# Decoder step with experts: five of nine embedding projections moved into the router, and the gather issued ahead of the scatter

## The diff under test

Five projections (tiles 8, 7, 6, 5, 4) run in the router, before, between and after its products. ScalarE copies each from PSUM to a side buffer and issues a store to scratch rows behind those of the experts; the rows are loaded into `prj[4]` to `prj[8]` after the experts. The transposes of tile 0 now stand behind the four projections that are left. In the expert loop GpSimd issues the gather of expert t+3 before it waits for the result of expert t-1 and scatters it. The inputs of the early projections are loaded earlier, `gfin` and those of the others later. Some semaphores are merged.

```diff
+KEPT = 4
+        def early_rows(n):
+            return rows(a["yrows"], 2 * NT + 1 + n)
...
# SyncE
             sp.wait_ge(og_rdy, NT)
+            sp.dma_start(wproj[0][0], a["w_proj"][:, 0, 0:512]).then_inc(pT_in, 16)
+            for n in range(KEPT, NT - 3):
+                sp.dma_start(pT[n], a["pT"][n]).then_inc(pT_in, 16)
             load_gu(0, 0, 0)
...
             load_gu(2, 0, 2)
             load_gu(3, 1, 3)
+            sp.wait_ge(pj_io, 16 * (NT - KEPT))
+            sp.dma_start(gfin, a["g_final"].to_broadcast([P, D])).then_inc(pw_in, 16)
+            for n in range(KEPT):
+                sp.dma_start(pT[n], a["pT"][n]).then_inc(pT_in, 16)
...
             for n in range(4):
                 load_y(n, n % 2)
+            for n in range(KEPT, NT):
+                sp.wait_ge(wl_lo, KC + n)
+                sp.dma_start(prj[n], early_rows(n)).then_inc(pj_io, 16)
...
# GpSimd
-            def expert_io(t, s):
+            def gather_ahead(t, s):
                 pl.wait_ge(xgT_ps, t + 2)
                 gather(t + 3, 1 - s, ids[:, t + 3:t + 4])
+
+            def scatter_done(t, s):
                 if t == 0:
                     pl.wait_ge(idy_rdy, 1)
                 pl.wait_ge(y_a, t + 1)
...
-            for t in range(NE - 1):
-                expert_io(t, t % 2)
+            gather_ahead(0, 0)
+            for t in range(1, NE - 1):
+                gather_ahead(t, t % 2)
+                scatter_done(t - 1, 1 - t % 2)
+            scatter_done(NE - 2, 0)
...
# ScalarE
+            def proj_early(i):
+
+                act.wait_ge(pr_ps, i + 1)
+                if i >= 2:
+                    act.wait_ge(pj_io, 32 * (i // 2))
+                act.activation(flat_side[i % 2].rearrange("p (a b) -> p a b", b=512),
+                               psum[:, 3 + 2 * (i % 2):5 + 2 * (i % 2), :], ACT.Copy).then_inc(pr_sb, 1)
+                act.wait_ge(pr_sb, i + 1)
+                act.dma_start(early_rows(NT - 1 - i), flat_side[i % 2]).then_inc(pj_io, 16)
...
-            for t in range(2):
-                for q in range(QS):
-                    split_gu(t, t, q)
+            proj_early(0)
+            split_gu(0, 0, 0)
+            split_gu(0, 0, 1)
+            proj_early(1)
+            for q in range(2, QS):
+                split_gu(0, 0, q)
+            proj_early(2)
+            split_gu(1, 1, 0)
+            split_gu(1, 1, 1)
+            proj_early(3)
+            for q in range(2, QS):
+                split_gu(1, 1, q)
             act.wait_ge(ids_ps, 1)
+            proj_early(4)
             xgT_out(0, 0)
...
-            for n in range(3):
+            for n in range(KEPT):
                 split_gate(2 * n)
                 split_gate(2 * n + 1)
-                proj_out(n)
-            for n in range(3, 5):
-                split_gate(n + 3)
-                proj_out(n)
+                if n < KEPT - 1:
+                    proj_out(n)
             h_square3(0, 0)
-            proj_out(5)
-            proj_out(6)
+            proj_out(KEPT - 1)
             x3T_out(0, 0)
-            proj_out(7)
             h_square3(1, 1)
-            proj_out(8)
...
# TensorE
+            project_early(0, [0])
             turn_xn2(NT - 1, 0)
             route(NT - 1, 0)
+            project_early(0, [1])
+            project_early(1, [0, 1])
 
 
             pe.wait_ge(M_rdy, 1)
             pe.matmul(psum[:, 0, 0:NT * NE], upper16[:], Msum, start=True, stop=True)
             pe.matmul(psum[:, 1, 0:NT * NE], ones16[:], Msum, start=True, stop=True).then_inc(rk_ps, 1)
+            project_early(2, [0, 1])
+            project_early(3, [0, 1])
...
             x.then_inc(ids_ps, 1)
+            project_early(4, [0, 1])
...
-            for n in range(NT):
+            for n in range(KEPT):
                 project_p(n)
-                if n == 6:
-                    turn_x3(0, 0)
+            turn_x3(0, 0)
```

More of the change, by code:

```diff
@@ L395, in bass_decoder_step @@
         ln_x = sem("ln_x")
-        ln_sub = sem("ln_sub")
         cT_rdy = sem("cT_rdy")
@@ L400, in bass_decoder_step @@
         wl_lo = sem("wl_lo")
-        g2_in = sem("g2_in")
         osq_rdy = sem("osq_rdy")
@@ L421, in bass_decoder_step @@
         rt = sem("rt")
-        ge_rdy = sem("ge_rdy")
-        gd_rdy = sem("gd_rdy")
         ev_rdy = sem("ev_rdy")
@@ L471, in bass_decoder_step @@
         std4_rdy = sem("std4_rdy")
+        pj_io = sem("pj_io")
         rst4_rdy = sem("rst4_rdy")
@@ L573, in _ @@
             sp.wait_ge(xs_rdy, NT)
-            sp.dma_start(g1[:], a["g_ffn"].to_broadcast([P, D])).then_inc(g2_in, 16)
+            sp.dma_start(g1[:], a["g_ffn"].to_broadcast([P, D])).then_inc(g1_in, 16)
             sp.wait_ge(z_chunk, 2)
@@ L643, in _ @@
             load_dn(1, 1, 1)
-            sp.dma_start(gfin, a["g_final"].to_broadcast([P, D])).then_inc(pw_in, 16)
             sp.dma_start(g1[:], a["g_ple"].to_broadcast([P, D])).then_inc(pw_in, 16)
@@ L648, in _ @@
                 sp.dma_start(wple[k], a["w_ple"][:, k]).then_inc(wple_in, 16)
-            sp.dma_start(wproj[0][0], a["w_proj"][:, 0, 0:512]).then_inc(pT_in, 16)
-            for n in range(NT - 3):
-                sp.dma_start(pT[n], a["pT"][n]).then_inc(pT_in, 16)
             load_gu(2, 0, 2)
             load_gu(3, 1, 3)
+            sp.wait_ge(pj_io, 16 * (NT - KEPT))
+            sp.dma_start(gfin, a["g_final"].to_broadcast([P, D])).then_inc(pw_in, 16)
+            for n in range(KEPT):
+                sp.dma_start(pT[n], a["pT"][n]).then_inc(pT_in, 16)
             def expert_io(t, s):
@@ L1095, in _ @@
             for b, (first, end) in enumerate(BLOCKS):
-                act.wait_ge(ln_x, b + 1)
+                act.wait_ge(ln_x, 2 * b + 2)
                 for c in range(CC):
@@ L1128, in _ @@
             xn2T_out(NT - 1, 0)
-            act.wait_ge(gd_rdy, 1)
-            act.activation(gsc, gd, ACT.Exp).then_inc(ge_rdy, 1)
             act.wait_ge(dv_rdy, 1)
+            act.activation(gsc, gd, ACT.Exp).then_inc(ev_rdy, 1)
+            act.wait_ge(dv_rdy, 2)
             act.activation(one["ev"], one["dv"], ACT.Exp).then_inc(ev_rdy, 1)
             warm(ACT.Silu, 2)
+            def proj_early(i):
[6 more added lines that the diff above has]
+                act.dma_start(early_rows(NT - 1 - i), flat_side[i % 2]).then_inc(pj_io, 16)
             def split_gu(t, s, q):
@@ L1248, in proj_out @@
             def proj_out(n):
-                act.wait_ge(pr_ps, n + 1)
+                act.wait_ge(pr_ps, NT - KEPT + n + 1)
                 if n >= 3:
@@ L1517, in scale_channels @@
                 over = [v[:, first:end].unsqueeze(1).to_broadcast([P, CC, end - first]) for v in (mean, rstdb)]
-                dve.tensor_tensor(cT[:, :, first:end], cT[:, :, first:end], over[0], ALU.subtract).then_inc(ln_sub, 1)
-                dve.wait_ge(ln_sub, b + 1)
+                dve.tensor_tensor(cT[:, :, first:end], cT[:, :, first:end], over[0], ALU.subtract).then_inc(ln_x, 1)
+                dve.wait_ge(ln_x, 2 * b + 1)
                 dve.tensor_tensor(cT[:, :, first:end], cT[:, :, first:end], over[1], ALU.mult).then_inc(ln_x, 1)
@@ L1572, in _ @@
             dve.memset(h[NS:P, NT - 1, :], 0.0)
-            dve.wait_ge(g2_in, 16)
+            dve.wait_ge(g1_in, 48)
             def mix(n, j):
@@ L1625, in _ @@
             step(dve.tensor_tensor(ohg, gsc, over(one["gm"], G), ALU.is_equal))
-            dve.tensor_tensor(gd, gl, over(one["gmax"], G), ALU.subtract).then_inc(gd_rdy, 1)
+            dve.tensor_tensor(gd, gl, over(one["gmax"], G), ALU.subtract).then_inc(dv_rdy, 1)
             gsel = prod[:, 0:NT, :].rearrange("p n (g e) -> p n g e", e=E)
@@ L1700, in _ @@
             step(dve.tensor_copy(plan[:, EXTRA + 2:EXTRA + 3], inc[:, NE - 1:NE]))
-            dve.wait_ge(ge_rdy, 1)
+            dve.wait_ge(ev_rdy, 1)
             step(dve.tensor_reduce(one["gsum"], gsc, AX, ALU.add))
@@ L1704, in _ @@
             step(dve.reciprocal(one["gw"], one["gsum"]))
-            dve.wait_ge(ev_rdy, 1)
+            dve.wait_ge(ev_rdy, 2)
             step(dve.tensor_scalar(one["gm"], one["ev"], 1.0, None, ALU.add))
@@ L1804, in mixed @@
                 dve.wait_ge(sg_rdy, n + 1)
-                dve.wait_ge(pr_sb, n + 1)
+                if n < KEPT:
+                    dve.wait_ge(pr_sb, NT - KEPT + n + 1)
+                else:
+                    dve.wait_ge(pj_io, 32 * (NT - KEPT))
                 dve.tensor_tensor(mixd[j], mixd[j], prj[n], ALU.mult).then_inc(mix_rdy, 1)
@@ L2195, in _, with project_early @@
             tiles(pe, mix)
+            def project_early(i, halves_of):
+                if not i:
+                    pe.wait_ge(pT_in, 16 * (2 * PC + NT - KEPT))
+                if i >= 2 and 0 in halves_of:
+                    pe.wait_ge(pr_sb, i - 1)
+                for half in halves_of:
+                    for k in range(PC):
+                        x = pe.matmul(psum[:, 3 + 2 * (i % 2) + half, :], pT[NT - 1 - i][:, k, :], wproj[k][half],
```

(9 more changed lines are left out.)

## The computation

```python
xn = rmsnorm(h, g_ffn)
h = h + hier_moe(xn, ...)        # 32 SwiGLU experts, FF 256; top group, then top 2 in it
xn = rmsnorm(h, g_ple)
h = h + sigmoid(xn @ w_ple_gate) * (p_l @ w_ple_proj)   # p_l: 256 wide, given as input
y = rmsnorm(h, g_final)
```

## Baseline

| what | before |
|---|---|
| timed, three executions | 1014.34, 1009.64, 1014.2 us; median 1014.2 |
| profiled execution, its own time | 1009.94 us |
| span of its profile | 1008.1 us |
| busy: PE, DVE, ACT, POOL | 91%, 70%, 49%, 20% |
| granted TensorE clock over the span | 0.965 |
| granted clock, slices of 453 to 504 us, in tenths | 6, 5 (nearly all others 8 or 9) |
| DMA, mean over the span | 191 GB/s |
| DMA, slices of 529 to 857 us | 288 to 392 GB/s |

### Profiler output for the unedited kernel

One profiled execution on the slowest core, in us unless ns is written; L12 is line 12 of the kernel. 1 busy time (PEld: TensorE's weight loads), 2 busy tenths in 40 slices (PEclk: granted clock), 3 DMA queues, 4 the chain that ended last, 5 costly groups with the idle time before them and its releaser, 6 DMA issues.

```text
span 1008.1 us, 13887 instructions
## 1 busy us (share of the span) xinstructions
PE 919.8 (91%) x4855; PEld 495.8 (49%) x4855; DVE 705.1 (70%) x846; ACT 489.7 (49%) x774; POOL 203.4 (20%) x197
## 2 busy tenths in 40 slices
PE   3999889999997889993299999999999999999995
PEld 2666545555554445552144555544444445445442
DVE  6689987898856644436867677676767667457774
ACT  5533043343437533324056556565556546446775
POOL 3000184990000211110111222212121223100000
PEclk9999989999999899996599999999999999999998
DMA  8346191001005222218579999999999987722421
GB/s 287 110 140 176 25 62 43 1 1 43 1 1 170 95 84 84 83 58 334 191 268 392 391 379 339 344 380 363 372 357 356 356 295 288 274 85 70 159 105 63
DMA packets 57444, 192.17 MB, mean 191 GB/s; under 512 B 19820, under 2 KB 25656, under 8 KB 42680
## 3 DMA queue, kind: packets, MB, share of 16 engines
q1 hardware_dynamic: 46104, 172.62, 49.2%
q0 software_dynamic: 11296, 18.98, 5.2%
HBM read 182.47 MB, written 31.10 MB: 212 GB/s over the span
## 4 chain that ended last, share of the span: by engine, by line
PE 67%; DVE 16%; DMA 8%; issue 5%; ACT 3%; POOL 1%; SPq 0%; DVEq 0%; POOLq 0%; ACTq 0%
PE psum L2224 14%; PE psum L2242 9%; PE psum L1909 9%; PE psum L2300 8%; PE psum L2114 8%; DVE arena L1333 7%; DMA arena<-xn,ids 6%; PE psum L2211 4%; PE psum L2290 3%; PE psum L2176 2%; DVE arena L1359 1%; PE psum L1869 1%; PE psum L1940 1%; DMA arena<-in_x 1%; PE psum L2167 1%
## 5 line engine op out<-in xcount | busy, mean ns | idle before, releaser
L2224 PE MATMUL psum<-arena 128*128 128x512 f16 x888 | 201.0, 383 | 4.4 <-DVE arena L1691 4.4
L1687 DVE TENSOR_TENSOR arena<-arena 128x1024 f16<-128x1024 f32 x148 | 174.3, 1218 | 2.6 <-ACT arena L1141 2.6
L1333 DVE SCALAR_TENSOR_TENSOR arena<-arena,wc 128x1024 f32<-128x1024 f32 x120 | 164.9, 1374 | 3.3
L1141 ACT ACTIVATE arena<-arena 128x1024 f16<-128x1024 f32 x148 | 147.2, 1048 | 0.0
L2224 PEld LDWEIGHTS psum<-arena 128*128 128x128 f16 x888 | 87.5, 99 | 104.0 <-DVE arena L1691 5.0
L2242 PE MATMUL psum<-arena 128*128 128x512 f32 x296 | 133.2, 593 | 1.2 <-DVE arena L1725 1.2
L1909 PE MATMUL psum<-arena 128*128 128x512 f16 x504 | 115.2, 386 | 0.0
L1869 PE MATMUL psum<-arena 128*128 128x384 f16 (+1 forms) x576 | 91.3, 321 | 0.8 <-DVE arena L1299 0.8
L2114 PE MATMUL psum<-arena 128*128 128x512 f16 x384 | 88.8, 389 | 3.1 <-DVE arena L1511 1.6
L2300 PE MATMUL psum<-arena 128*128 128x512 f16 x384 | 84.3, 379 | 0.0
L809 POOL DMA_INDIRECT yrows<-arena,idy x31 | 35.1, 1131 | 238.7 <-DVE arena L1725 231.1
(11 more groups left out here) (300 smaller groups left out, 1167.6 us busy)
## 6 DMA issues: line engine op xcount, KB each, us to landing
arena<-in_w_gu SPq DMA_DIRECT2D x74, 1024.0 KB, 8.8
arena<-in_w_dn SPq DMA_DIRECT2D x37, 1024.0 KB, 7.0
arena<-yrows SPq DMA_DIRECT2D x18, 512.0 KB, 4.7
side<-in_w_tok SPq DMA_DIRECT2D x16, 388.0 KB, 3.6
arena<-in_x SPq DMA_DIRECT2D x9, 512.0 KB, 4.7
xn<-arena SPq DMA_DIRECT2D x9, 512.0 KB, 2.9
out_y<-arena SPq DMA_DIRECT2D x9, 512.0 KB, 3.0
arena<-in_w_cv SPq DMA_DIRECT2D x4, 1024.0 KB, 7.4
```

Source lines behind the costliest of these rows:

```text
L1141: act.activation(wsp[s][0][:, part], wgu[s][:, part], ACT.Copy).then_inc(ws_hi, 1)
L1333: dve.scalar_tensor_tensor(acc, src, w[:, k:k + 1], acc, ALU.mult, ALU.add).then_inc(conv, 1)
L1687: dve.tensor_tensor(wsp[s][1][:, part], wgu[s][:, part], wsp[s][0][:, part], ALU.subtract).then_inc(ws_lo, 1)
L2224: x = pe.matmul(psum[:, 2 + s, :], xgT[s][w][:, k, :], wsp[s][m][:, k, :], start=k + w + m == 0, stop=k == KC - 1 and w == 1)
```

## On the chip

The kernel now needs 1.3% less time.

The kernel after takes 999.53 us in the median of four executions (995.82, 1001.42, 997.97, 1001.09), the kernel before 1012.52 beside it (1009.64 to 1014.34). The ratio is 0.987, with a 95% interval of 0.9827 to 0.9913: 13 us faster, somewhere between 9 and 17.5 (1.3%, between 0.9% and 1.7%). The profiled executions were 1009.94 us before (span 1008.1) and 995.82 us after (span 994.0).

What follows compares the result with a forecast made beforehand. TensorE was taken to bound the kernel in both stretches that matter most. 1014.2 us less 7.5 (tail), 1 (router) and 4 (gather) is 1001.7; with part of the spread recovered, 999.5, range 993 to 1005.

Steps and rivals of the forecast that it cites:

- recovered spread: Timed median against profiled execution, 4 us apart: part may be the gather's wait; recovering it takes 1001.7 to 999.5 us.
- The tail: After the last expert: 17.2 us of projections leave, gate product starts 10 us earlier, lower clock returns 2 to 3; net 7.5.
- The gather: In the expert loop: gathers issued behind a scatter lose 3.9 us; issuing some 7 us earlier removes it all; 4 taken.
- The rival: Expert loop, gather changed alone: weight traffic holds the loop, not issue order; stretch stays at 366 us or more; no chance given.
- The router: In the router: projections fit into TensorE's idle gaps, busier gaps may keep the clock up, saving 1 to 2 us; 1 taken.
- The reloads: After the experts: scratch reloads are needed only from the fifth tile on, so they should be hidden; no size given.

## Review

### Why the prediction was right in its total, and where terms were wrong

**What made the kernel faster** is two gains of about equal size that add up. The gather issued ahead of the scatter, alone, took the kernel from 1013.4 to 1006.3 us (7.1 us, between 4.3 and 9.6); the five projections moved, alone, to 1007.1 (6.3 us, between 2.4 and 7.8); both gave 13.0. The forecast was 999.5 us in a range of 993 to 1005, and 999.53 was measured. That the two agree so closely is luck: the forecast took 14.7 us off a median of 1014.2, the measured gain is 13.0 us from a median of 1012.5. For the moved projections it counted 8.5 us (7.5 in the tail, 1 in the router) where they alone gave 6.3, and for the gather 4 where it alone gave 7.1; the 2.2 us that it took off as recovered spread made up most of what the gather's term lacked.

**The tail: right.** The forecast said that 17.2 us of projections leave, but that the gate product then waits for combining, norm and copies of tile 0, so that 10 us are gained and not 17, of which 2 to 3 go to a lower clock: 7.5 net. The profile shows a start 9.4 us earlier (22.5 us after the start of the first projection, 31.9 before), and a first gate product of 7.41 us where it was 5.18. Net, the stretch from the last down product to the second transposes fell from 40.6 to 33.5 us. With five projections left at the end and not four, that stretch is 31.8 us: the fifth projection would only have filled an idle wait, and the wait costs clock. The mean granted clock over the transposes and the first gate product is 0.63 with four and 0.86 with five; over the first gate product of the kernel before it is 1.00. The 1.6 us are the transposes (1.97 against 1.09 us) and the gate product (7.41 against 6.67). The Trainium skill, "TensorE: Matmul & The Clock Gate", Part 1, says that the throttled state is the default and that activity releases it; the trace agrees: after 4.21 us without work the transposes took 1.97 us, after 0.78 us only 1.09.

**The gather: right mechanism, the size was too small.** Eleven experts of the profiled execution took 110.68 us, 10.06 each and not 9.71; the forecast took from this a term of 4 us. With the gather put ahead and nothing else changed the kernel gained 7.1 us, and 4 lies just outside the interval of 4.3 to 9.6. In the profile with the moved projections but the old order, the loop took 369.7 us, against 366.5 in the profile of before and 362.5 to 363.4 in four profiles with the new order: what the late gather costs differs by execution, some 4 us in the one and some 7 in the other. The step that was mis-sized is that one execution stood for all. The margin makes such a difference plausible: 10.5 us between issue and need, for a transfer that took 9.9 us in the median and 11.35 where it was late. What lengthens a gather in one execution and not in another is not shown. The forecast allowed for this only as "part of the spread" of the timed runs. The rival, that weight traffic would hold the loop anyway, fell: with the gather alone changed the loop took 362.5 us, and in the kernel after TensorE was busy without a break from 525 to 790 us while 371 and then 373 GB/s were moved. The Trainium skill, "DMA: Bandwidth & Descriptors", Queues, rings and completion order, says that each DMA engine takes turns between the queues it has work for; that fits a gather of some 10 us while the DMA is over 95% busy, though no run took the weights' traffic away.

**The router: wrong.** The forecast gave 1 us of gain, since a busier TensorE would keep its clock. The clock did rise (granted 0.50 to 0.81 from 475 to 500 us), and the last logits came 10.6 us after the eighth tile's transposes and not 12.3. But VectorE's routing steps also wait for the last store of `xn2`, which now stood behind 0.5 MB more of loads and landed 8.54 us after its issue. For a fair comparison the profiles have to be paired, since the stretch ahead of the router takes some 447 us in two of the six and some 453 in the others, whatever the kernel. In the pair at 447 us the store landed in 8.54 us with these loads and in 6.0 without them (only the gather changed); among those at 453 us it took 7.34 with them (7.32 with 0.4 MB of them) and 4.5 in the kernel before. In both kernels without the loads it was there before the logits, and nothing waited for it. The routing steps began 14.7 us after the eighth tile's transposes, where they had begun at 12.5. The router takes 47.5 to 49.0 us in three profiles with early projections and 47.4 and 47.8 in two without: no gain, perhaps a loss of 1 us. With the 1 MB load of the first down weights issued behind that store, the store lands in 5.78 us and the router takes 46.0. The step that failed is that only TensorE was looked at in the router, and not the queue ahead of the store. The first two gate products of the experts also stayed slow (7.03 and 7.04 us, as before), with TensorE idle for 2.49 and 1.88 us ahead of them. The idle time alone does not set their length: after the same two gaps they took 8.23 and 5.36 us in the profile with the gather alone changed.

**The reloads: right.** The early projections go to memory and come back after the experts; these reloads were held to be hidden, and the stretch in which they are used, from the second transposes of the tail to the end, takes 101.0 us as before.

**Spread.** The two profiles differ by 14.1 us, close to the medians, but by other parts: 5.6 us of it lie ahead of the router, where profiles of the same code differ as much (447.8 and 452.6 us), and the profiled execution of before had one of the cheaper loops. Half of the 5.6 is again clock: 24 products near 138 us took 8.12 us in the profile of before and 5.29 in that of after (mean granted clock from 100 to 150 us 0.93 and 0.97).

### What to carry to other kernels

When work is moved away from the engine that sets the end, follow the chain that is uncovered, and move only as much as it leaves room for: here the last of five projections bought nothing in the tail (33.5 us with it moved, 31.8 without) and cost clock. In an in-order issuing engine, put the request whose buffer is free first and the one that waits for a result second; compare the time from issue to need with the time from issue to landing, since a margin of 0.6 us in the median was a loss in both profiles that had it, 4 us in the one and 7 in the other. New loads ahead of a store in one queue delay whoever waits for the store: 0.5 MB of them added some 2.5 to 2.8 us here. And before two profiles are subtracted, check a stretch whose code did not change.

### What was not expected of the hardware

- The stretch ahead of the router, with the same instructions, has two lengths in six profiles: 447.1 and 447.8 us, or 452.6 to 452.8.
- Gathers of the same size took 9.9 us in the median from issue to landing in the kernel before and 8.0 in the kernel after, where the order of gather and scatter differs.
- With the gathers early, ScalarE waited in the loop for expert weights, 5.0 us in seven waits. TensorE itself waited for no weights in the loop. The profile of after lists these waits so:

```profile
ACT arena L1163 <- DMA arena<-in_w_gu: 5.0, 7, 1.2
```
